# An unread TensorE product per step of the second attention, and a new order of transfers, blocks and page units, in an 8-core decoder layer

## The chip, the cores and the metric

The kernel is one program that runs on the eight cores of one Trainium2 chip at the same time. Each core computes one of the eight prompts and sixteen of the 128 sample sequences; the cores exchange nothing. The metric is the device time of the slowest core in microseconds (us). Five engines of a core work side by side, each through its own list of instructions: TensorE (PE, matrix products into PSUM), VectorE (DVE), ScalarE (ACT), GpSimd (POOL, here only the queue that issues weight and cache transfers) and SyncE (SP, here the queue of the plain loads and stores). They meet only at semaphores.

## What is computed

One decoder layer for two groups that share the weights. Cut to what matters here:

```
h  = x * (1 + scale1) + shift1
p  = h @ w_in        (columns: FoX q,k,v, forget logits, Diff q,k,v, gates A and B)
A: forgetting attention, 8 heads x 64,  logit += c_t - c_s, c = cumsum(log sigmoid f), causal
B: differential attention, 4 heads (q/k halves 64, v 128), ALiBi, (softmax1 - lambda softmax2) V, RMSNorm
m  = sigmoid(gA) * (oA @ w_branch_a) + sigmoid(gB) * (oB @ w_branch_b)
x  = LN(ALPHA * x + gate1 * (m @ w_out))
x  = LN(ALPHA * x + gate2 * SwiGLU(x * (1 + scale2) + shift2))
```

The prompt group is one sequence of 2048 tokens a core. The sample group is 16 sequences of 8 new tokens a core, each of which attends to 2048 past tokens that lie in a paged cache: 16 pages of 128 tokens for each sequence, so 256 pages a core, found through a page table. The cumulated forget values of the past come from a second paged table (`cache_logf_fox`, `clf` in the kernel).

## The kernel before, in words

**Stages of the prompt group.** All engines walk one list, `STEPS`. Phase "1f" (blocks `P1F`) projects Q, K, V of the first attention and the sample group's Q, K, V; "2f" is the first attention (X = 0), 160 steps of one 512-token query chunk, one pair of heads and one 128-token key block; "1d" projects K and V of the second attention, "2d" is the second attention (X = 1), again 160 steps. Phase "3" (32 steps) is gates and branch products, "4" (16 token tiles) is the product with w_out with residual and LayerNorm, "F0" is the gate/up product of the first half of the tokens; a down product, the second half and its down product follow. In the trace, 1f ends near 230 us, 2f runs to 572, 1d to 660, 2d to 999, phase 3 to 1265, phase 4 to 1416, F0 to 1650.

**A step of an attention (L710 to L746, `attend`).** PE computes the scores of step i: two products of 64 rows (L721), one in the upper and one in the lower half of the rows of the array, into a pair of PSUM banks (ring "s", two pairs). ACT exponentiates them (L992 for the first attention, L995 for the second), DVE masks the diagonal block, and PE multiplies by V (L742) for step i - 3. So score products of step i wait until ACT has emptied the pair of step i - 2.

**The page units of the sample group.** The 256 pages are handled in `UNITS` = 64 units of four, put between the steps above. A unit has five parts: `score` (PE, L522, 32 products from four key pages), `biased` (DVE, L1090 and L1092), `exp` (ACT, L889), `values` (PE, L534 and L536, from the four value pages) and `summed` (DVE, L1099 or L1101). `score(u)` waits for `summed(u-1)`, since both use PSUM bank 0, and for each of its four pages. `make_plan` gives each part a planned time and puts it behind the first step whose planned end is not earlier. Planned times are sums of fixed costs in `make_steps` (0.6 + 1.8 for a full step of the second attention, 8.5 for a step of phase 3 or 4, 5.0 for one in F0); they only order the work. Units start at `FIRST_UNIT` (planned 52.4) and end at `LAST_UNIT` (planned 1406.9), evenly spaced: (1406.9 - 52.4) / 64 = 21.16. `exp` stands 5.0 behind `score`, `values` 0.45 of the spacing, 9.5.

**Transfers.** A page is a gather of 0.5 MB (L1600, cast from f32 to bf16) into one of `NP` = 7 slots. Page n may start when `values` has read page n - 7: so of the four pages of unit u + 1, three are fetched after `values(u-1)` and the fourth only when `values(u)` has read its first page. Weights come in 0.5 MB blocks into `NW` = 5 slots (two more for VA) that are freed by "done" events. All of these are issued by POOL in the one fixed list `ORDER`, sorted by planned due time (a page 30 ahead of its score, but not before its slot is planned to be free; a weight block 50 ahead of its use). A transfer whose slot isn't free blocks all that stand behind it. Behind the block QBs 1 POOL also issues two gathers of past forget values into the single buffer `Lst` (`pool_program`, at L1648 and on); the second waits for DVE's event "scan 0", which comes in `past()`, behind phase 1f's blocks QA 0, QA 1 and QBs. `x` transposed (`xpT`) is loaded by SP in 32 slices of 256 KB into eight slots and turned into `hT` by ACT (L930), one 512-token chunk after another in QA 0.

**Phase 4.** For each of 16 tiles PE makes 16 products of 512 columns, DVE adds the residual and takes the moments (L1199, L1201, L1181, L1184), ACT takes the root (L901), DVE inverts it (L1189, L1191), ACT normalizes twice (L910, L912). `exp` of a unit stands in ACT's list behind the tile's normalization.

## Time and profile before

| | |
|---|---|
| three runs | 2079.95 us median, 2074.1 to 2085.33 us |
| the profiled execution | 2037.6 us |
| its span on the slowest core (core 1) | 2036.0 us |
| spans of the eight cores | 1998.2 to 2036.0 us |
| busy share of PE, PE weight loads, DVE, ACT, POOL | 72%, 38%, 37%, 33%, 18% |
| DMA queue of POOL (casting) | 198.75 MB, 64.7% of the 16 engines' span |
| DMA queue of SP | 71.32 MB, 11.4% |
| mean granted TensorE clock of core 1 | 0.837 |

How to read it: the profile is one execution on the slowest core. Engine shares are averages over stages with different limits, so the stretches below matter more than the totals. The DMA share is the mean busy share of the core's 16 DMA engines; packets overlap, so it can pass 1. The granted clock has two levels in this trace, 0.5 (1.2 GHz) and 1.0 (2.4 GHz); a mean between them is a mixture in time. The profiled execution is 2.0% shorter than the median of the timed runs.

### The profile page before, as it was taken

How to read it: one execution, taken by the hardware profiler on the slowest of the kernel's cores; microseconds unless marked ns; L12 is line 12 of the kernel's file. 1: busy time of each engine (PE TensorE's matmuls, PEld its weight loads, DVE VectorE, ACT ScalarE, POOL GpSimd, SP SyncE). 2: the span in 40 equal slices, each digit the busy share in tenths (PEclk: the TensorE clock that was granted, in tenths of full speed). 3: DMA queues.
4: the chain of work that ended last, by engine and by line, in shares of the span. 5: the costliest groups of instructions: out<-in, count | busy, mean ns of one | idle time of the engine just before them, and what ended most of it. 6: DMA issues, size and time to landing. Idle time of an engine off the chain costs nothing.

```text
span 2036.0 us, 33443 instructions; the slowest of 8 cores (1998.2 to 2036.0 us)
## 1 busy us (share of the span) xinstructions
PE 1473.8 (72%) x12656; PEld 782.3 (38%) x12656; DVE 746.8 (37%) x1740; ACT 671.8 (33%) x1016; POOL 365.3 (18%) x406
## 2 busy tenths in 40 slices
PE   0545577686777477777578877465779869799995
PEld 0232234343343244454344443233334434355542
DVE  0231233121222555444233323455213428722287
ACT  0511355565532345555221111346422111211111
POOL 2020112232121011223122222111221210011000
PEclk9867778788888567778698989688889989899998
DMA  9668979999899447678586959788996993454212
GB/s 159 159 100 149 174 131 146 158 171 144 141 163 187 94 85 124 102 122 134 102 150 107 158 100 165 175 202 201 196 166 91 170 159 116 122 65 63 32 63 103
DMA packets 186846, 272.22 MB, mean 134 GB/s; under 512 B 17184, under 2 KB 127680, under 8 KB 186688
## 3 DMA queue, kind: packets, MB, share of 16 engines
q0 software_dynamic: 148544, 198.75, 64.7%
q1 hardware_dynamic: 38144, 71.32, 11.4%
q8 instruction: 104, 1.70, 0.4%
q14 instruction: 54, 0.44, 0.1%
HBM read 430.65 MB, written 36.52 MB: 229 GB/s over the span
## 4 chain that ended last, share of the span: by engine, by line
PE 50%; DMA 21%; DVE 14%; issue 6%; ACT 6%; another core or an unknown queue 1%; POOL 1%; DVEq 1%; SPq 0%; ACTq 0%; POOLq 0%
PE ps L506 32%; DMA rp<-cpool,idx 9%; PE ps L742 5%; PE ps L721 4%; PE ps L650 3%; PE ps L534 2%; DMA wr<-w_ada 2%; PE ps L522 2%; DMA wr<-w_in 2%; ACT r L992 2%; DMA vdp<-r 2%; DMA wr<-w_bb 1%; DMA wr<-w_fu 1%; DVE bnst L1181 1%; DMA r<-xpT 1%
## 5 line engine op out<-in xcount | busy, mean ns | idle before, releaser
L506 PE MATMUL ps<-r,wr 128*128 128x512 bf16 (+1 forms) x3168 | 629.9, 363 | 84.0 <-DMA wr<-w_bb 22.6
L506 PEld LDWEIGHTS ps<-r,wr 128*128 128x128 bf16 x3168 | 293.5, 102 | 403.5 <-issue 142.0
L1600 POOL DMA_INDIRECT rp<-cpool,idx x256 | 247.6, 967 | 1028.1 <-PE ps L536 975.6
L742 PE MATMUL ps<-r 128*128 128x65 bf16 (+1 forms) x2176 | 194.8, 238 | 61.0 <-DVE r L1353 19.6
L992 ACT ACTIVATE r<-ps,biasF 128x512 bf16<-128x512 f32 (+3 forms) x320 | 177.4, 626 | 149.0 <-PE ps L721 107.1
L995 ACT ACTIVATE r<-ps,biasD 128x1024 bf16<-128x1024 f32 (+3 forms) x160 | 153.2, 983 | 145.5 <-PE ps L721 103.0
L721 PE MATMUL ps<-r 64*128 64x512 bf16 (+3 forms) x640 | 140.2, 433 | 75.5 <-ACT r L992 30.7
L742 PEld LDWEIGHTS ps<-r 128*128 128x128 bf16 x2176 | 131.5, 111 | 155.6 <-issue 151.3
L1441 DVE TENSOR_TENSOR r<-ps,r 128x512 bf16<-128x512 f32 x88 | 60.5, 691 | 260.9 <-PE ps L506 226.3
L506 PE MATMUL ps<-rp,r 128*128 128x512 bf16 x704 | 153.4, 381 | 0.0
L1033 ACT ACTIVATE r<-ps 128x512 f32<-128x512 f32 (+1 forms) x110 | 58.3, 533 | 277.7 <-PE ps L506 263.5
L534 PE MATMUL ps<-rp 128*128 128x16 bf16 x2048 | 76.3, 173 | 85.4 <-ACT rp L889 85.1
L522 PE MATMUL ps<-rp 128*128 128x16 bf16 x2048 | 67.6, 171 | 94.3 <-DMA rp<-cpool,idx 69.0
L506 PE MATMUL ps<-wr,r 128*128 128x512 bf16 x392 | 104.3, 428 | 31.7 <-DMA wr<-w_out 16.1
L534 PEld LDWEIGHTS ps<-rp 128*128 128x128 bf16 x2048 | 73.5, 100 | 97.3 <-issue 94.3
L1426 DVE SCALAR_TENSOR_TENSOR r<-r,ps 128x512 f32<-128x512 f32 x64 | 43.6, 687 | 169.6 <-PE ps L506 158.0
L522 PEld LDWEIGHTS ps<-rp 128*128 128x128 bf16 x2048 | 63.5, 99 | 104.7 <-issue 100.1
L506 PEld LDWEIGHTS ps<-rp,r 128*128 128x128 bf16 x704 | 69.1, 98 | 83.4 <-issue 1.4
L1387 DVE TENSOR_TENSOR r<-r,tri_b 128x256 bf16<-128x256 bf16 x128 | 36.0, 291 | 170.7 <-ACT r L992 78.8
L1009 ACT ACTIVATE r<-ps 128x512 f32<-128x512 f32 x64 | 38.1, 596 | 156.5 <-PE ps L506 152.5
L721 PEld LDWEIGHTS ps<-r 64*128 64x128 bf16 x640 | 33.7, 96 | 145.3 <-issue 136.7
L506 PEld LDWEIGHTS ps<-wr,r 128*128 128x128 bf16 x392 | 41.2, 108 | 85.6 <-issue 53.2
(215 smaller groups left out, 1364.6 us busy)
## 6 DMA issues: line engine op xcount, KB each, us to landing
wr<-w_ada POOLq DMA_DIRECT2D x24, 512.0 KB
wr<-w_in POOLq DMA_DIRECT2D x24, 512.0 KB
wr<-w_fg POOLq DMA_DIRECT2D x22, 512.0 KB
wr<-w_fu POOLq DMA_DIRECT2D x22, 512.0 KB
r<-xpT SPq DMA_DIRECT2D x32, 256.0 KB, 8.1
r<-xp SPq DMA_DIRECT2D x16, 512.0 KB
zkeep<-r SPq DMA_DIRECT2D x16, 512.0 KB, 6.3
r<-zkeep SPq DMA_DIRECT2D x16, 512.0 KB, 3.8
```

The lines of the kernel that those rows point to most:

```text
L506: ins = pe.matmul(out, lhsT=l, rhs=r, start=(i == 0), stop=(i == len(pairs) - 1))
L522: ins = pe.matmul(psum[0][:, j * 128 + blk * 16:j * 128 + blk * 16 + 16], lhsT=kpage[n % NP][:, blk * 128:(blk + 1) * 128], rhs=QBD[:, blk ...
L534: pe.matmul(psum[0][:, blk * 16:(blk + 1) * 16], lhsT=vpage[n % NP][:, blk * 128:(blk + 1) * 128], rhs=PTs[u % 2][:, j, blk * 16:(blk + 1) ...
L650: ins = pe.matmul(p_[:, :], lhsT=l, rhs=r, start=(k == 0), stop=(k == 7))
L721: ins = pe.matmul(psum[bank["e", X, i] + x][:, 0:(4 - j0) * 128], lhsT=KT[r0:r0 + 64, ks, kb * 128:(kb + 1) * 128], rhs=QT[r0:r0 + 64, 4 * ...
L742: ins = pe.matmul(out, lhsT=PT[i % NPT][:, x, j * 128:(j + 1) * 128], rhs=V[:, kb, 2 * ks + x if X == 0 else ks, :], start=first, stop=Fal ...
L992: ins = act.activation(out=PT[i % NPT][:, x, j0 * 128:512], in_=sp_[:, x, 0:(4 - j0) * 128], func=AF.Exp, bias=biasF[:, c, kb, 2 * ks + x: ...
L995: ins = act.activation(out=PT[i % NPT][:, :, j0 * 128:512], in_=sp_[:, :, 0:(4 - j0) * 128], func=AF.Exp, bias=biasD[:, c, kb, ks:ks + 1], ...
L1033: act.activation(out=sg[u % 2][:, 0:n], in_=ps("gu", f, c, 0)[:, 0:n], func=AF.Silu).then_inc(*by_act.up("gu", f, c, 0))
L1426: dve.scalar_tensor_tensor(out=gtmp[br], in0=gate[i % 2][br], scalar=1.0, in1=ps("br", f, c, br)[:, :], op0=ALU.add, op1=ALU.mult).then_in ...
L1441: dve.tensor_tensor(out=out, in0=ps("gu", f, c, 1)[:, 0:n], in1=sg[u % 2][:, 0:n], op=ALU.mult).then_inc(*by_dve.up("a", f, c))
L1600: return pool.indirect_dma_start(out=out, out_offset=None, in_=table, in_offset=bass.IndirectOffsetOnAxis(ap=index, axis=0))
```

## The change

1. `P1F` has another order: QA 0, QBs 0, QA 1, QBs 1, KBs 0, KA 0, KBs 1, KA 1, VBs 0, VA 0. `FIRST_UNIT`, the sixth block, is now KA 0 (planned 51.1).
2. The page units are spread over all of the plan but phase 4: spacing (1406.9 - 51.1 - 136) / 64 = 19.06. A unit whose time would lie later than 18 before the end of phase 3 is shifted by 140, behind phase 4. Inside a unit `exp` goes from 5.0 to 9.0, `values` from 9.5 to 14.0 and `summed` from 13.0 to 17.5 behind `score`.
3. The first seven pages get the fixed due time 1.0, which puts them in `ORDER` behind the block KBs 0, ahead of KA 0.
4. The second gather of past forget values has a buffer and a semaphore of its own (`Lst[1]`), so POOL no longer waits for "scan 0".
5. In the second attention each step begins with one more TensorE product, 128 rows x 256 columns, on keys as both operands, into the bank of the step's own scores. Nobody reads it; the score product that follows overwrites it.

By the plan's own arithmetic, the units whose score stands in 2f go from 17 to 19, in 1d from 3 to 4, in 2d from 17 to 18, in phase 3 from 12 to 13, in phase 4 from 7 to 1 (its next to last tile), in F0 from 5 to 6.

```diff
-P1F = [("QA", 0), ("QA", 1), ("QBs", 0), ("QBs", 1), ("KBs", 0), ("KBs", 1), ("VBs", 0), ("KA", 0), ("KA", 1), ("VA", 0)]
+P1F = [("QA", 0), ("QBs", 0), ("QA", 1), ("QBs", 1), ("KBs", 0), ("KA", 0), ("KBs", 1), ("KA", 1), ("VBs", 0), ("VA", 0)]
...
-    gap = (t1 - t0) / UNITS
+    t2, t3 = ends[key["3", 31, 0]], ends[key["4", 15, 0]]
+    gap = (t1 - t0 - (t3 - t2)) / UNITS
     for u in range(UNITS):
         tu = t0 + gap * u
+        if tu > t2 - 18.0:
+            tu += t3 - t2 + 4.0
         place(tu, "score", u)
         place(tu + 3.0, "biased", u)
-        place(tu + 5.0, "exp", u)
-        place(tu + 0.45 * gap, "values", u)
-        place(tu + 0.45 * gap + 3.5, "summed", u)
+        place(tu + 9.0, "exp", u)
+        place(tu + 14.0, "values", u)
+        place(tu + 17.5, "summed", u)
...
-        ORDER.append((max(SCORED[n // 4] - KLEAD, VALUED[(n - NP) // 4] if n >= NP else -1e6), 1, ("page", n)))
+        ORDER.append((max(SCORED[n // 4] - KLEAD, VALUED[(n - NP) // 4]) if n >= NP else 1.0, 1, ("page", n)))
...
-        Lst = r1d[:, 0:1024]; Pf = r1d[:, 1024:2048].rearrange("p (h s) -> p h s", s=128)
+        Pf = r1d[:, 1024:2048].rearrange("p (h s) -> p h s", s=128)
...
+        Lst = [r1d[:, 0:1024], rp[:, o:o + 2048].bitcast(F32)]
...
+                        if X == 1:
+                            pe.matmul(ps("e", X, i)[:, 0:256], lhsT=KT[:, ks, kb * 128:(kb + 1) * 128], rhs=KT[:, ks, 0:256], start=True, stop=True)
                         for x in range(2):
                             r0 = 64 * x
...
-                    dve.wait_ge(lg_got, hf)
+                    dve.wait_ge(lg_got[hf], hf)
...
+                    pool.wait_ge(by_dve, "made")
                     for hf in range(2):
-                        pool.wait_ge(by_dve, "made")
-                        if hf:
-                            pool.wait_ge(by_dve, "scan", 0)
-                        gather(Lst, clf, ptT[:, hf:hf + 1]).then_inc(*lg_got.up(hf, by=16))
+                        gather(Lst[hf], clf, ptT[:, hf:hf + 1]).then_inc(*lg_got[hf].up(hf, by=16))
```

## Rows read from the trace of the kernel before

**Rows 1.** The chain that ended last, summed by line, whole span.
```profile
by line: PE ps L506 32.2%; DMA rp<-cpool,idx 8.6%; issue 6.4%; PE ps L742 5.0%; PE ps L721 3.8%; PE ps L650 2.7%; PE ps L534 2.2%; DMA wr<-w_ada 2.1%; PE ps L522 1.8%; DMA wr<-w_in 1.7%; ACT r L992 1.6%; DMA vdp<-r 1.6%; DMA wr<-w_bb 1.5%; 
```

**Rows 2.** Stretches: window, length, busy us and instructions by engine, clock, DMA share, GB/s.
```profile
60.00:123.00 63.00, 39.67 (x318) 20.45 (x316) 14.88 (x46) 23.70 (x34) 0.18 (x1) 0.87 0.37 107
123.00:177.00 54.00, 12.62 (x90) 9.31 (x90) 6.75 (x17) 3.98 (x9) 14.73 (x16) 0.53 1.08 164
...
230.00:572.00 342.00, 248.31 (x3028) 134.08 (x3028) 84.76 (x239) 195.66 (x361) 83.78 (x88) 0.80 0.91 148
...
660.00:999.00 339.00, 221.28 (x2610) 140.74 (x2610) 161.56 (x571) 161.34 (x177) 64.73 (x68) 0.69 0.69 113
...
1265.00:1416.00 151.00, 78.93 (x720) 42.51 (x721) 74.25 (x156) 67.02 (x78) 21.78 (x23) 0.77 0.86 195
1416.00:1650.00 234.00, 189.25 (x1257) 92.18 (x1256) 67.62 (x117) 60.48 (x82) 53.43 (x62) 0.90 1.03 157
```

**Rows 3.** Timeline of POOL, 50 to 145 us: start, us, instruction, idle before.
```profile
123.01 0.98 POOL L1600 DMA_INDIRECT r<-clf,ptT  x1 [62.83 <-PE ps L678]
```

**Rows 4.** Waits of PE, 0 to 230 us: total us, times, longest.
```profile
PE ps L506 <- DMA wr<-w_in: 31.5, 3, 15.1
...
PE ps L522 <- DMA rp<-cpool,idx: 8.2, 3, 3.1
```

**Rows 5.** DMA queues: packets, MB, share of 16 engines over the span.
```profile
q0 software_dynamic: 148544, 198.75, 64.7%
```

**Rows 6.** Waits of PE in 2f, 2d, 3 (two), 4 (two), F0.
```profile
PE ps L522 <- DMA rp<-cpool,idx: 15.5, 4, 8.1
...
PE ps L522 <- DMA rp<-cpool,idx: 10.4, 4, 8.0
...
PE ps L534 <- ACT rp L889: 21.5, 7, 3.5
...
PE ps L522 <- DMA rp<-cpool,idx: 6.7, 3, 2.6
...
PE ps L534 <- ACT rp L889: 46.1, 6, 10.1
PE ps L506 <- DMA wr<-w_out: 16.1, 1, 16.1
...
PE ps L522 <- DMA rp<-cpool,idx: 14.8, 3, 10.7
```

**Rows 7.** Chain in order of time: a unit's fourth page, issue to landing.
```profile
460.11 17.18 DMA rp<-cpool,idx
...
565.80 5.21 DMA rp<-cpool,idx
...
909.02 6.99 DMA rp<-cpool,idx
```

**Rows 8.** Timeline of phase 4: values of a unit, moments of two successive tiles.
```profile
1317.70 0.36 PE L534 MATMUL ps<-rp 128*128 128x16 bf16 x8 [9.54 <-ACT rp L889]
...
1334.80 0.21 DVE L1184 BATCH_NORM_AGGREGATE stat<-bnst 128x2 f32<-128x12 f32 x1
...
1341.40 0.21 DVE L1184 BATCH_NORM_AGGREGATE stat<-bnst 128x2 f32<-128x12 f32 x1
```

**Rows 9.** Second attention, PE in two stretches: length, PE busy, clock, DMA share, GB/s.
```profile
834.00:844.00 10.00, 7.48 (x132) 1.00 0.59 84
872.00:878.00 6.00, 5.96 (x67) 0.50 0.22 37
```

**Rows 10.** Timeline of the same: full steps at either level.
```profile
842.69 4.13 ACT L995 ACTIVATE r<-ps,biasD 128x1024 bf16<-128x1024 f32 x4 [1.83 <-PE ps L522]
...
875.58 0.61 PE L721 MATMUL ps<-r 64*128 64x512 bf16 x2
876.12 1.05 PE L742 MATMUL ps<-r 128*128 128x129 bf16 x8
877.10 0.61 PE L721 MATMUL ps<-r 64*128 64x512 bf16 x2
```

More of the change, by code:

```diff
@@ L451, in build_program @@
         consts = Count(nc, "constants_landed"); conds = Count(nc, "conditions_landed"); ptabs = Count(nc, "page_table_landed")
-        wfa_got = Count(nc, "wfa_landed"); lg_got = Count(nc, "past_logf_landed")
+        wfa_got = Count(nc, "wfa_landed"); lg_got = [Count(nc, f"past_logf_landed{i}") for i in range(2)]
         x_got = [Count(nc, f"xT_in_slot{i}") for i in range(8)]; xs_got = Count(nc, "xsT_landed")
@@ L460, in build_program @@
         y_out = [Count(nc, f"y_stored{i}") for i in range(3)]; ys_out = Count(nc, "ys_stored"); xs2_got = Count(nc, "xs_landed")
-        every = [filled, by_act, by_dve, by_pool, *w_got, *page_got, wd_got, consts, conds, ptabs, wfa_got, lg_got, *x_got, xs_got, *st_out,
+        every = [filled, by_act, by_dve, by_pool, *w_got, *page_got, wd_got, consts, conds, ptabs, wfa_got, *lg_got, *x_got, xs_got, *st_out,
                  lf_out, ba_got, mod_out, *g_out, g_back, *xt_got, *z_out, bc_got, bc2_got, bcs_got, bcf_got, *zt_got, *y_out,
@@ L1289, in past @@
                 for hf in range(2):
-                    dve.wait_ge(lg_got, hf)
+                    dve.wait_ge(lg_got[hf], hf)
                     if hf:
                         dve.wait_ge(filled, "bias", 0, 1)
-                    L3 = Lst.rearrange("p (r h) -> p h r", h=8)
+                    L3 = Lst[hf].rearrange("p (r h) -> p h r", h=8)
                     for h in range(8):
```

## The prediction, made before the changed kernel ran

> **What bounds the kernel now.** I read the chain of waits first. PE's products hold most of it, but the largest item that isn't PE work is the page gather, 8.6% of the span or 175 us [rows 1]. Then I cut the span into stages [rows 2]: no engine is full anywhere before F0. In both attentions PE is busy 65 to 73%, at a mean clock of 0.69 to 0.80. In phase 4 PE is busy 52%. The DMA engines are at 0.91 in 2f and 1.03 in F0, but at 0.37 from 60 to 123 us and then at 1.08. So the kernel is a PE list that is held up by other things, different ones by stage, and each part of the change must be weighed in its own stage. The third view was PE's waits by stage [rows 4, 6].
>
> **Part 1, the start (gather without its wait, early pages, block order).** POOL stood idle 62.8 us, until DVE had made scan 0, in front of the second forget gather [rows 3]; nothing behind it in the list could be issued. That is why the DMA share is 0.37 before 123 us and 1.08 after [rows 2], and why PE then waits 31.5 us for w_in and 8.2 us for the first pages [rows 4]; of the 31.5, two waits of 15.1 and 11.3 lie behind 123 us. The wait of POOL goes. Cost of one 0.5 MB block: 64.7% of 2036 us over 198.75 MB is 6.6 us a MB, 3.3 us a block [rows 5]. KBs 0 and seven pages move ahead of 123 us: 8 x 3.3 = 26 us of DMA time, and 0.63 x 63 = 40 us were free there [rows 2]. They fit, but they share the engines with the xT slices, for which ACT and PE wait in QA 0: the part that can't be hidden lies between 0 and 17 us, and I take 6. VA 0 must still wait for the end of `past()` and blocks KA 1, VBs and the next pages, but with KBs 0, KA 0 and KBs 1 already landed PE has work meanwhile, which is what the block order is good for; it is costed at nothing, and without that cover VA's two blocks and KA 1 would show as 10 us. Removed: 26.4 + 8.2 + 4.5 (the second gather's flight between the scans, an estimate from its position) = 39. Less 6: **-33**, bounds -15 and -42.
>
> By the Trainium skill ("DMA: Bandwidth & Descriptors", Queues, rings and completion order) each DMA engine round-robins between the queues that have work. By that rule the xT slices would get half of the engines while pages are queued and the start would gain some 22 instead of 33. The trace before has no stretch with both, so it doesn't decide.
>
> **Part 2, the unit's new shape.** `values` moves from 9.5 to 14.0 behind `score`, and the spacing falls from 21.2 to 19.1. So from `values(u)` to `score(u+1)` there are 5.1 planned us where there were 11.6. The fourth page of unit u+1 is fetched only when `values(u)` has begun. Issue to landing it took 5.2, 7.0 and 17.2 us [rows 7]; most are near 7, and the long ones stood behind weight blocks. With 1 us of `values` and 0.8 us for the three other pages, PE now needs it 6 us after its issue. I take a mean lateness of 2.4 us in 2f (lower bound 0.5, all near 7 less what PE would wait for anyway; upper bound 4, DMA share above 1).
> - 2f: 19 x 2.4 = 46, a quarter of it inside waits for ACT and DVE: 35, against 15.5 before [rows 6], so +20; two more units at 2.5 to 3.2 us of PE (nine groups of eight products, 0.36 each at most [rows 8]), +6. Together **+26**. The DMA side agrees: share 0.91 of 342 us plus 8 blocks of 3.3 is 337 us [rows 2, 5], just full.
> - 1d: one more unit, its waits mostly beside the stores that end the phase: **+3**.
> - 2d: the DMA share is 0.69, so 1.9 us each, 18 x 1.9 x 0.75 = 26 less 10.4 [rows 6], less a few us of waits for `exp`, plus one unit: **+15**.
> - Phase 3: the 21.5 us that PE waits for `exp` go [rows 6]. But by the plan's arithmetic six pairs (45/46, 46/47, 49/50, 50/51, 53/54, 54/55) get `values(u)` and `score(u+1)` behind the same step, 3 us apart, where the fourth page is at best 5 and typically 8 us away: 6 x 5 = 30, the seven others 1 each, one more unit 2.5, less 21.5 and 6.7: **+10**.
> - F0: pages 228 to 234 are fetched in phase 4, so F0 fetches the same 21 pages as before; one more `values`, and the shorter distance at a DMA share of 1.03: **+7** on waits of 14.8 [rows 2, 6].
>
> **Part 3, phase 4 without units.** PE waited 46.1 us there for `exp` in six waits, 9.5 in one of them [rows 6, 8]: `exp` stands behind the tile's normalization on ACT, so each unit ties PE to the end of DVE's and ACT's chain, and DVE then waits for the next product. Without a unit two tiles are 6.6 us apart (1334.80 to 1341.40 [rows 8]). 16 x 6.6 = 106. The wait of 16.1 for w_out falls, since WO 2 and WO 3 stand behind one page instead of four, by three blocks to 6. 106 + 6 = 112 against 151 [rows 2]: **-39**. What is late next is DVE itself (4.6 us of work and a round trip to ACT in each tile). If PE, less dense, ran the whole phase at 1.2 GHz, a tile would be 7 to 8 us and the gain 20; that is the lower bound, 50 the upper.
>
> **Part 4, the unread product.** 160 products of 256 columns. At 2.4 GHz that is 0.11 us each, at 1.2 GHz 0.21 (eight of 129 columns take 1.05 [rows 10], less their drain). At the high level a full step is bound by ACT: four exponentials in 4.13 us, 1.03 each [rows 10], with PE busy 75% even with a unit inside [rows 9], so the product costs nothing there. At the low level PE is busy 5.96 of 6.00 us [rows 9] and a step takes 1.52 (875.58 to 877.10 [rows 10]): there the product adds 0.2. The mean clock in 2d is 0.69 [rows 2], that is 38% of the time high and 62% low. If the denser PE kept the clock high, a PE-bound step would go from 1.52 to 1.03. Not all steps are PE-bound; of the 96 full ones, 60 at the low level, some 30. Bounds: +20 (no change of clock, and the products also behind DVE's stalls) to -40 (2d wholly high, full steps that stand in mixtures too). I take a clock near 0.8, which turns some 25 of them (25 x 0.5 = 12) against 4 us of added product: **-8**.
>
> A rule of the Trainium skill speaks against this product ("TensorE: Matmul & The Clock Gate", Part 3, The mechanism): a weight load overlaps a running product only when their row groups differ. A full-row product in front of the two 64-row ones takes that overlap away, and by it the sum would be 160 x 0.1 = 16 worse. The trace shows the pair running side by side (0.61 us for both [rows 10]), no full-row product in front of it.
>
> **Sum.** -33 + 26 + 3 + 15 + 10 + 7 - 39 - 8 = -19. On the profiled execution: 2037.6 - 19 = 2019. The three runs have a median of 2080, 2% above it; I carry the difference over: 2080 - 19 = **2061 us**.
>
> **Rivals.**
> - A, the fourth page decides (slower). One mechanism: `values` so close to the next `score` that PE waits on every gather, in all stages but phase 4. Over 62 units my sum holds 135 us of such waits; each further 0.3 us of mean lateness costs 19, so it decides from a mean of 2.5 us. At 3.3, as when the long landings of rows 7 become common at a denser DMA queue, it is +55: 2116. For it: 2f is just full. Against: when PE waits, the queue empties. 0.14.
> - B, the clock doesn't rise. 2d is 20 slower instead of 8 faster: 2061 + 28 = 2089, within or just below the slower bound. For it: at the low level PE is already busy 99% [rows 9] and the clock did stay low. 0.14.
> - C, the clock stays high through 2d: -40 instead of -8, 2029. For it: each step gets a sixth more columns (256 on 1544), at the high level too. 0.13.
> - D, the start and phase 4 don't do what they say: xT is slowed by the pages as much as the later waits shrink (-15), and phase 4 runs at the low clock (-20). 2061 + 18 + 19 = 2098, slower by under 1%. 0.09.
>
> **How the numbers follow.** The sum as it stands has 0.50, with its own range 2035 to 2085. 0.5% is 10 us, about what a measurement of this kernel can tell from no change. Faster by more: 0.50 x 0.85 + 0.13 + 0.14 x 0.4 = 0.61 and some of A's and D's milder ends, 0.64. Slower by more: A 0.12, B 0.03, D 0.05, the sum's tail 0.03, so 0.22. Between: 0.14. The range leaves out the far half of A and the best tenth: 2010 to 2102.
>
> **What would show it.** POOL's wait before the second forget gather is gone and the first product of 2f comes near 190 instead of 223. PE's waits for pages in 2f and phase 3 grow from 15.5 and 6.7 to about 45 and 35, and the line waiting is always the fourth page. Phase 4 is 112 us with moments 6.6 apart. 2d's granted clock rises above 0.75; if it doesn't, part 4 is wrong. If the page waits grow past 200 us in all, A holds; if 2f starts later than 205, part 1 is wrong.

## The result, and the profile after

The changed kernel takes **2141.9 us** (median of four runs, 2140.5 to 2163.0). The kernel before, run beside it, takes 2077.0 us. The ratio is 1.037 with a 95% interval of 1.019 to 1.055: slower by 3.7%, where 0.9% faster was predicted. 2141.9 lies outside the range 2010 to 2102. The profiled execution took 2142.6 us, its span on core 1 is 2141.0 us.

In some executions the cores of one die (cores 0 to 3, or 4 to 7) are granted a lower mean clock and end later; the medians below hold such executions and the plain ratios leave them out, and "by undisturbed dies" stands for a ratio of die spans (the median of a die's four cores, averaged over the executions in which its mean clock was above 0.81), first of cores 0 to 3, then of cores 4 to 7.

First the page of the kernel after: the queue and the chain, then one group (line, busy us and mean ns of one, idle us before it and who ended most of it).

```profile
q0 software_dynamic: 148544, 198.75, 58.9%
...
PE ps L510 37%; DMA rp<-cpool,idx 15%; PE ps L748 5%; PE ps L727 3%; PE ps L654 3%; DMA wr<-w_ada 2%; DMA r<-xpT 2%; PE ps L526 2%; PE ps L538 2%; ACT r L998 1%; DMA wr<-w_fu 1%; DMA wr<-w_in 1%; SPq L1749 1%; DMA r<-xp 1%; DVE bnst L1187 1%
...
L526 PE MATMUL ps<-rp 128*128 128x16 bf16 x2048 | 71.3, 171 | 264.4 <-DMA rp<-cpool,idx 152.4
```

The same wait of `score` over the span of the kernel before (PE's waits: total us, times, longest):

```profile
PE ps L522 <- DMA rp<-cpool,idx: 69.0, 21, 10.7
```

The gathers moved the same 198.75 MB in slightly less engine time (58.9% of 2141 is 1261 us, against 1317 [rows 5]). Still their share of the chain went from 8.6% [rows 1] to 15%. Pages cost no more; they are waited for more. The unit's `score` (L526 here, L522 before) stood 264 us in front of its products, 152 of it for a page.

Next the stretches of the kernel after, with the columns of [rows 2]: three at the start, then 2f, 2d, phase 3, phase 4 and F0.

```profile
60.00:90.00 30.00, 12.71 (x48) 5.50 (x48) 7.90 (x43) 16.69 (x22) 9.58 (x10) 0.89 1.07 237
90.00:123.00 33.00, 8.72 (x23) 3.07 (x24) 0.69 (x1) 9.68 (x13) 0.00 (x0) 0.56 0.78 163
123.00:167.00 44.00, 30.96 (x296) 20.65 (x295) 18.22 (x55) 6.05 (x12) 1.84 (x2) 0.73 0.20 27
239.00:601.00 362.00, 258.28 (x3129) 139.90 (x3129) 89.42 (x249) 194.64 (x362) 87.44 (x92) 0.80 0.87 148
702.00:1059.00 357.00, 237.88 (x2859) 150.35 (x2860) 156.07 (x547) 161.20 (x177) 72.09 (x76) 0.75 0.60 109
1075.00:1360.00 285.00, 218.98 (x1827) 111.79 (x1825) 86.59 (x154) 50.27 (x93) 63.37 (x63) 0.87 0.67 115
1360.00:1511.00 151.00, 81.67 (x414) 36.82 (x413) 76.88 (x153) 61.27 (x78) 12.69 (x14) 0.79 0.65 157
1511.00:1787.00 276.00, 220.15 (x1348) 103.05 (x1347) 66.88 (x113) 56.57 (x76) 57.05 (x66) 0.84 0.93 150
```

In 2f and 2d the DMA engines are idler than before (0.91 to 0.87, 0.69 to 0.60), and yet PE waits more for pages. So it isn't that the engines are full: a page is asked for too shortly before it is needed. The early transfers are there (1.07 from 60 us), but the hole of 0.37 [rows 2] has only moved: 0.20 from 123 to 167 us.

Each stage from one marker instruction to the next (first `hT`, first and last exponential of each attention, first and last sigmoid of phase 3, first SiLU of F0, DVE's first instruction of the down product), core 1 of both kernels, in us:

| stage | before | after | difference | predicted |
|---|---|---|---|---|
| conditioning | 52.8 | 60.4 | +8 | 0 |
| 1f | 177.8 | 178.3 | +1 | -33 |
| 2f | 339.1 | 362.2 | +23 | +26 |
| 1d | 102.8 | 100.5 | -2 | +3 |
| 2d | 313.5 | 357.2 | +44 | +15 - 8 |
| 2d to 3 | 18.5 | 15.9 | -3 | 0 |
| phase 3 | 256.3 | 284.7 | +28 | +10 |
| phase 4 | 176.6 | 151.0 | -26 | -39 |
| F0 | 246.9 | 275.9 | +29 | +7 |
| rest | 351.7 | 354.8 | +3 | 0 |

The differences add up to 105 us, what lies between the two profiled executions; against the medians it is 65. (The conditioning isn't touched: it is 50 to 63 us from core to core in both kernels.) Core 1 stands for the others: on the mean of all eight cores 1f differs by +2, 2f by +28, 1d by +10, 2d by +45, phase 3 by +30, phase 4 by -30 and F0 by +30, and only 1d looks otherwise than in the table (core 1 had the longest 1d before). The waits of PE show what stands in each stage. The kernel after, 0 to 239 us, 2f, 2d, phase 3, phase 4, F0 in this order; total us, times, longest:

```profile
PE ps L510 <- ACT r L936: 29.9, 3, 14.6
PE ps L526 <- DMA rp<-cpool,idx: 12.0, 2, 7.5
PE ps L510 <- DMA wr<-w_in: 12.0, 1, 12.0
...
PE ps L526 <- DMA rp<-cpool,idx: 35.0, 13, 8.0
...
PE ps L526 <- DVE rv L1107: 39.3, 10, 7.2
PE ps L526 <- DMA rp<-cpool,idx: 30.0, 7, 12.2
...
PE ps L526 <- DMA rp<-cpool,idx: 36.1, 8, 7.9
PE ps L526 <- DVE rv L1107: 13.3, 8, 2.5
...
PE ps L510 <- DVE r L1205: 21.5, 5, 14.4
...
PE ps L510 <- DMA wr<-w_out: 13.4, 1, 13.4
...
PE ps L526 <- DMA rp<-cpool,idx: 22.2, 5, 7.8
PE ps L526 <- DVE rv L1107: 9.7, 3, 6.4
```

Against [rows 4, 6] three things are to be seen. The page waits are two to three times as long in the attentions (35.0 against 15.5, 30.0 against 10.4) and five times in phase 3 (36.1 against 6.7). The waits for `exp` in phase 3 and 4 are gone, as was wanted (85.1 us over the span before, under 4 now). And there is a wait that hardly stood in the kernel before: `score` on DVE's `summed` (L1105, L1107), 86.4 us over the span, where the kernel before had 16.2. In 2d it is the largest. On all eight cores the page waits of `score` are 66 to 106 us before and 152 to 185 after, those for `summed` 10 to 16 and 79 to 87.

How that wait comes about stands in the timeline of the kernel after, at the end of a query chunk in 2d (start us, us, instruction, idle time before it):

```profile
710.83 0.55 DVE L1359 TENSOR_TENSOR r<-ps,small 128x384 f32<-128x384 f32 x1
...
718.84 0.69 DVE L1383 TENSOR_TENSOR r<-r,gsub 128x512 bf16<-128x512 f32 x1
...
719.84 0.42 DVE L1107 TENSOR_TENSOR rv<-ps,rv 128x256 f32<-128x256 f32 x1
720.55 0.60 PE L526 MATMUL ps<-rp 128*128 128x16 bf16 x17 [7.16 <-DVE rv L1107]
```

DVE runs the chunk's whole closing chain, some 9 us almost without a gap, and `summed` is behind it in the same list. In the plan `summed` is 17.5 behind its `score` and the next `score` comes at 19.1: 1.6 planned us of slack, where the kernel before had 21.2 - 13.0 = 8.2.

### The profile page after: what moved, and what is told of

Read it like the earlier page. It is cut to its first block, busy times and chain, and to the rows that moved or that the text cites. A ratio compares the mean times of both kernels' runs of the same rounds, so it can differ in the third digit from the quotient of the medians.

```text
span 2141.0 us, 33771 instructions; the slowest of 8 cores (2120.0 to 2141.0 us)
## 1 busy us (share of the span) xinstructions
PE 1536.8 (72%) x12816; PEld 801.5 (37%) x12816; DVE 750.5 (35%) x1740; ACT 657.2 (31%) x1006; POOL 366.6 (17%) x406
## 3 DMA queue, kind: packets, MB, share of 16 engines
q0 software_dynamic: 148544, 198.75, 58.9%
## 4 chain that ended last, share of the span: by engine, by line
PE 54%; DMA 24%; DVE 11%; issue 5%; ACT 3%; SPq 1%; DVEq 1%; POOL 0%; another core or an unknown queue 0%; ACTq 0%; POOLq 0%
PE ps L510 37%; DMA rp<-cpool,idx 15%; PE ps L748 5%; PE ps L727 3%; PE ps L654 3%; DMA wr<-w_ada 2%; DMA r<-xpT 2%; PE ps L526 2%; PE ps L538 2%; ACT r L998 1%; DMA wr<-w_fu 1%; DMA wr<-w_in 1%; SPq L1749 1%; DMA r<-xp 1%; DVE bnst L1187 1%
## 5 line engine op out<-in xcount | busy, mean ns | idle before, releaser
L510 PE MATMUL ps<-r,wr 128*128 128x512 bf16 (+1 forms) x3168 | 652.4, 371 | 84.1 <-ACT r L936 29.9
L510 PEld LDWEIGHTS ps<-r,wr 128*128 128x128 bf16 x3168 | 299.0, 104 | 419.5 <-issue 184.5
L526 PE MATMUL ps<-rp 128*128 128x16 bf16 x2048 | 71.3, 171 | 264.4 <-DMA rp<-cpool,idx 152.4
L748 PE MATMUL ps<-r 128*128 128x65 bf16 (+1 forms) x2176 | 189.1, 234 | 47.3 <-DVE r L1346 12.1
L510 PE MATMUL ps<-rp,r 128*128 128x512 bf16 x704 | 169.5, 409 | 0.0
L526 PEld LDWEIGHTS ps<-rp 128*128 128x128 bf16 x2048 | 63.2, 99 | 281.3 <-issue 280.0
L727 PE MATMUL ps<-r 64*128 64x512 bf16 (+3 forms) x640 | 134.1, 415 | 15.0 <-ACT r L998 13.3
L510 PE MATMUL ps<-wr,r 128*128 128x512 bf16 x392 | 104.3, 428 | 49.8 <-DVE r L1205 21.5
L1653 POOL DMA_DIRECT2D wr<-w_fu x22 | 19.7, 897 | 473.9 <-PE ps L510 408.6
```

The costliest lines, as they stand in the source:

```text
L510: ins = pe.matmul(out, lhsT=l, rhs=r, start=(i == 0), stop=(i == len(pairs) - 1))
L526: ins = pe.matmul(psum[0][:, j * 128 + blk * 16:j * 128 + blk * 16 + 16], lhsT=kpage[n % NP][:, blk * 128:(blk + 1) * 128], rhs=QBD[:, blk ...
L727: ins = pe.matmul(psum[bank["e", X, i] + x][:, 0:(4 - j0) * 128], lhsT=KT[r0:r0 + 64, ks, kb * 128:(kb + 1) * 128], rhs=QT[r0:r0 + 64, 4 * ...
L748: ins = pe.matmul(out, lhsT=PT[i % NPT][:, x, j * 128:(j + 1) * 128], rhs=V[:, kb, 2 * ks + x if X == 0 else ks, :], start=first, stop=Fal ...
```

## The experiments

Ratios are to the kernel before on the same chip, with 95% intervals. "Over all runs" marks a ratio from the logarithms of every run of both kernels. The profiled executions are of different chips and of their slowest cores, so where cores differ I give the mean of the eight.

### 1. Which half of the unit's new shape costs?

The old offsets in the changed kernel:

```diff
-        place(tu + 9.0, "exp", u)
-        place(tu + 14.0, "values", u)
-        place(tu + 17.5, "summed", u)
+        place(tu + 5.0, "exp", u)
+        place(tu + 9.5, "values", u)
+        place(tu + 13.0, "summed", u)
```

> The changed kernel with exp, values and summed 5.0, 9.5 and 13.0 behind score as before, all else changed. If the compressed tail of the unit costs (86 us of waits for summed and 152 for pages, against 16 and 69 before, less 81 us of exp waits that went), it falls by 60 to 90 us, to 2050 to 2080. If the denser spacing of 19.1 costs by itself, it falls by under 30.

Measured: 2104.7 us, ratio 1.016 [1.005, 1.027]. That gives back 37 of the 65 us, between the two cases of the expectation. On the slowest cores 2d goes from 357 to 329; on the mean of the eight cores 2d is 24 shorter, 2f 12 and phase 3 8. Phase 4 (152) and F0 (276) stay as they were.

The spacing of 19.1 beside phase 4 alone, in the kernel before, at the old offsets:

```diff
-    gap = (t1 - t0) / UNITS
+    t2, t3 = ends[key["3", 31, 0]], ends[key["4", 15, 0]]
+    gap = (t1 - t0 - (t3 - t2)) / UNITS
...
+        if tu > t2 - 18.0:
+            tu += t3 - t2 + 4.0
```

> The kernel before with the units spread over all but phase 4 (spacing 19.1), offsets 5.0, 9.5, 13.0, nothing else. If the denser spacing costs by itself, phase 4 is 25 us shorter and 2f, phase 3 and F0 together 50 to 60 us longer: 2076 + 29 = 2105. If the denser spacing is harmless and phase 4's gain is real, 2076 - 30 = 2046.

The offsets alone, in the kernel before, at the spacing of 21.2:

```diff
-        place(tu + 5.0, "exp", u)
-        place(tu + 0.45 * gap, "values", u)
-        place(tu + 0.45 * gap + 3.5, "summed", u)
+        place(tu + 9.0, "exp", u)
+        place(tu + 14.0, "values", u)
+        place(tu + 17.5, "summed", u)
```

> The kernel before with exp, values, summed 9.0, 14.0, 17.5 behind score at the old spacing of 21.2: 7.2 planned us from values to the next score instead of 11.7, 3.7 from summed instead of 8.2. If the late tail costs by itself, +15 to +35, to about 2100; if it costs only together with the spacing of 19.1, 2076 within 10, or faster by what the exp waits (85 us) were worth.

Measured: spacing alone 2113.1, ratio 1.031 [1.018, 1.044]; offsets alone 2112.2, ratio 1.029 [1.022, 1.035]. Either half makes the kernel slower by itself, and each by more than its expectation said (medians +46 and +45 us, where +29 and at most +35 stood). Waits of PE over the span, spacing alone (whose `score` is L525), then offsets alone:

```profile
PE ps L525 <- DMA rp<-cpool,idx: 131.3, 34, 13.9
PE ps L537 <- ACT rp L892: 28.9, 17, 8.3
PE ps L525 <- DVE rv L1104: 21.5, 8, 4.4
```

```profile
PE ps L522 <- DMA rp<-cpool,idx: 71.2, 28, 7.0
PE ps L534 <- ACT rp L889: 67.7, 9, 25.2
PE ps L522 <- DVE rv L1101: 37.3, 16, 6.3
PE ps L522 <- DVE rv L1099: 22.1, 7, 6.6
```

They don't split cleanly. The spacing makes page waits (69 to 131 us here, 100 to 172 from core to core) and takes the gain of phase 4 (152, where 177 stood before), but F0 goes to 280 and phase 3 to 275. The offsets make the waits for `summed` (16 to 59). They make page waits too: the 71 us of this core are the least of the eight, and on the five cores 0 to 3 and 6 the page waits are 123 to 148 us, where the kernel before has 66 to 106. (On cores 4 to 7 a part of `score`'s idle time is put down to "issue" and not to a page, 15 to 49 us; with it every core of this run has 115 to 148.) With units still in phase 4 the offsets make that stage 214 instead of 177, while F0 stays at 246. The two ratios together are 6.0%; the 38 us (1.8%) that the offsets cost in phase 4 are not there once the units have left it, and 4.2% is near the 3.7% of the whole.

### 2. Is `summed` what 2d lacks?

```diff
-        place(tu + 17.5, "summed", u)
+        place(tu + 15.0, "summed", u)
```

> The changed kernel with summed at 15.0 instead of 17.5 behind score, one planned us behind values. If the waits of score for summed cost time of their own, they fall from 86 us to under 40 and the whole by 25 to 45 us, to about 2105. If PE would then only stand at the fourth page instead, which it needs at nearly the same moment, the whole falls by under 15.

```profile
PE ps L526 <- DMA rp<-cpool,idx: 157.9, 41, 11.6
PE ps L526 <- DVE rv L1107: 28.3, 11, 5.4
```

Measured: 2142.4 us, ratio 1.036 [1.027, 1.045], the same time as the kernel after. The wait for `summed` fell from 86 to 34 us and nothing came of it in the whole: 2d is 348 and 2f 371 on this core, 343 and 365 on the mean of the eight, where the kernel after has 351 and 361. Two waits stand at the same place, and with the later one shortened PE stands at the other.

### 3. Is it the fourth page?

The fourth group of key products reads the third page's keys, so that `score` needs three pages; the fourth is waited for ahead of `values`. The outputs of the sample group lack the keys of the fourth page.

```diff
-                    pe.wait_ge(page_got[n % NP], n)
+                    m = n if j < 3 else n - 1
+                    pe.wait_ge(page_got[m % NP], m)
...
-                        ins = pe.matmul(psum[0][:, j * 128 + blk * 16:j * 128 + blk * 16 + 16], lhsT=kpage[n % NP][:, blk * 128:(blk + 1) * 128],
+                        ins = pe.matmul(psum[0][:, j * 128 + blk * 16:j * 128 + blk * 16 + 16], lhsT=kpage[m % NP][:, blk * 128:(blk + 1) * 128],
...
+                    pe.wait_ge(page_got[n % NP], n)
```

> The changed kernel, but each unit's fourth score is made with the third page's keys (the fourth page's keys are left out of the scores), and the fourth page is waited for in values. All transfers stay. If PE's waits for the fourth page are what costs, they fall from 154 us to under 30 and the whole by 60 to 100 us, to about 2060. If PE would stand there anyway, at summed or because the DMA engines are full, the whole falls by under 30.

```profile
PE ps L527 <- DVE rv L1109: 67.4, 24, 7.1
PE ps L527 <- DMA rp<-cpool,idx: 40.7, 20, 4.5
```

Measured: 2078.3 us against 2067.0 for the kernel before, 1.005 over all runs [0.996, 1.014], 1.010 and 1.009 by undisturbed dies. So all of the loss but about 1% goes with that one wait. The page waits that are left, 41 us where under 30 was expected, are for the first three pages. Phase 3 is 254.5 and F0 254.1, each within 8 us of what it was before the change; 2d is still 343 on this core (320 on core 0), where `summed` is waited for. On the mean of the eight cores the edit takes 31 us from phase 3, 21 from F0, 22 from 2d, and only 3 from 2f (361 to 358, 333 before): there the fourth page isn't what makes the stage longer. And in F0 the granted clock is back at 0.91.

That kernel leaves work out. The same wait can be taken away with all the work in, by an eighth page buffer; the room comes from keeping one copy each of two scratch tiles.

```diff
-NW, NP = 5, 7
+NW, NP = 5, 8
...
-        PTs = [rp[:, o + i * 512:o + i * 512 + 512].rearrange("p (j c) -> p j c", c=128) for i in range(2)]; o += 1024
-        tmpS = [rp[:, o + i * 1024:o + (i + 1) * 1024].bitcast(F32) for i in range(2)]
+        PTs = [rp[:, o:o + 512].rearrange("p (j c) -> p j c", c=128)] * 2; o += 512
+        tmpS = [rp[:, o:o + 1024].bitcast(F32)] * 2
...
-                        if n >= 2:
-                            act.wait_ge(filled, "pv", n - 2)
+                        if n >= 1:
+                            act.wait_ge(filled, "pv", n - 1)
...
-                        if u >= 2:
-                            dve.wait_ge(by_act, "sexp", u - 2)
+                        if u >= 1:
+                            dve.wait_ge(by_act, "sexp", u - 1)
```

So `exp` and `biased` now wait for the unit before, and no longer for the one before that. The order in which pages and weights are issued moves a little too, as a page's slot is planned to be free earlier.

Alone, in the kernel before:

> The kernel before with eight page slots instead of seven (the room comes from single buffers for a unit's biased scores and exponentials, which score's wait for summed makes enough). The fourth page is then fetched a unit earlier. PE's wait for pages falls from 69 us to under 25. If PE's waits there are on the path, 2076 - 30 = 2046; if the plan's distance already hides them behind other work, within 10 of 2070.

With the new spacing and the new offsets (start and product as in the kernel before):

> Eight slots with the changed units (spacing 19.1 beside phase 4, offsets 9.0, 14.0, 17.5), block order, gathers, first pages as before the change and no product. If the fourth page is what made the changed units slow, this is at 2142 - 60 = 2080 or below, with waits for pages under 50 us and waits for summed still at 80. If summed costs just as much once the page is there, it stays above 2110.

With the new spacing and the old offsets:

> Eight slots with the changed spacing and the old offsets (5.0, 9.5, 13.0). Without eight slots this was 2113, 46 above before. If the distance to the fourth page is all that was wrong with leaving phase 4 out, phase 4 keeps its 25 us, F0 and phase 3 come back to 250 and 258 us, and the whole is 2045, faster than before. If the DMA engines are too full at a spacing of 19.1, F0 stays near 275 and the whole above 2075.

Waits of PE in the second of these (new spacing and offsets, eight buffers):

```profile
PE ps L525 <- DVE rv L1104: 93.3, 26, 15.3
PE ps L525 <- issue: 40.4, 47, 2.6
PE ps L525 <- DVE rv L1102: 17.3, 10, 2.9
PE ps L525 <- DMA rp<-cpool,idx: 17.3, 10, 3.4
```

Measured against 2097.9 on the same chip, as medians, over all runs, and by undisturbed dies:

| eight buffers | us | over all runs | by undisturbed dies |
|---|---|---|---|
| alone | 2058.7 | 0.977 [0.964, 0.991] | 0.991, 0.988 |
| new spacing and offsets | 2090.5 | 0.996 [0.982, 1.011] | 1.014, 1.005 |
| new spacing alone | 2093.0 | 0.994 [0.977, 1.012] | 1.012, 0.998 |

With eight buffers the unit's new shape costs 0.5 to 1.4% against the kernel before, where with seven the whole change cost 3.7%. Waits for pages are 17 to 71 us from core to core, or 52 to 72 with what stands under "issue", where the kernel after has 152 to 185; F0 is 256 instead of 276 and phase 3 260 instead of 285. 2d stays at 349 on this core, now for `summed` (111 us over the span). The result lies between the two cases of its expectation (2080 and 2110). Against eight buffers alone the new shape still costs 2.4% and 1.7% by undisturbed dies, so the eighth buffer doesn't make it harmless.

The third of these missed its forecast of 2045. Phase 4 is 151 us, F0 came back to 250 as said, phase 3 to 267 instead of 258, and the whole stayed long: against eight buffers alone it is 2.1% and 1.0% longer by undisturbed dies (two executions). On the mean of the eight cores 2f is 14 us longer, 1d 8, 2d 10, phase 3 18 and F0 10, with page waits of 38 to 122 us. So the denser spacing costs by itself even when a page is asked for a unit earlier.

Eight buffers alone were run once more, on another chip, for an interval:

> The kernel before with eight page buffers instead of seven (one scratch buffer each for the scores' and the transposed values' temporaries pays for the room), once more for an interval. If the page buffer is what the fourth page of a step waits for (theory: a page buffer comes free too late, and the fourth page's landing sets the end of its score), the ratio to the kernel before stays under 1: 0.97 to 0.99, with the waits for pages of PE at 45 us or so where they were 69. If the first look at it was the spread of two chips' runs alone (rival), the ratio is 0.995 to 1.005.

```profile
PE ps L522 <- DMA rp<-cpool,idx: 22.4, 12, 5.0
PE ps L522 <- DVE rv L1101: 10.5, 5, 4.0
```

Measured: 2061.6 us against 2078.5, 0.990 over all runs [0.977, 1.003]. Alone this run falls between the two theories, and its interval reaches no change. Both chips together (the mean of their two log ratios) give 0.983 [0.975, 0.992]; by undisturbed dies the ratio is 0.988 and 0.991 here, and 0.991 and 0.988 on the first chip. So by the closer comparison the kernel before with eight buffers is the fastest kernel of this study, by about 1% under the kernel before. The page waits, 66 to 106 us from core to core before, are 18 to 59 here.

### 4. The start

The second forget gather's own buffer, alone, in the kernel before:

```diff
-                        if hf:
-                            pool.wait_ge(by_dve, "scan", 0)
-                        gather(Lst, clf, ptT[:, hf:hf + 1]).then_inc(*lg_got.up(hf, by=16))
+                        gather(Lst[hf], clf, ptT[:, hf:hf + 1]).then_inc(*lg_got[hf].up(hf, by=16))
```

> The kernel before with the second forget gather's own buffer alone; order of blocks and pages as before. POOL's 62.8 us wait goes, but the blocks behind it are KBs 1 (free only when QA 0 is done) and then the pages. If removing the wait is worth what the prediction said without the early pages' harm to xT, 1f ends 15 to 25 us sooner and the whole is 2076 - 20 = 2056. If the hole in the DMA queue only moves behind the wait of VA 0, as the trace after the change suggests, 1f ends under 10 us sooner.

Measured: 2068.8 us against 2067.0, 0.998 over all runs [0.986, 1.011]. 1f is 168 us, 10 shorter than core 1 before and 7 shorter than core 4 of that trace, 5 to 6 shorter on the mean of the eight cores. No difference is left at the end that these runs can tell (0.997 and 1.000 by undisturbed dies).

The early pages, moved behind the block KBs 1, past the slices of `x` transposed:

```diff
-        ORDER.append((max(SCORED[n // 4] - KLEAD, VALUED[(n - NP) // 4]) if n >= NP else 1.0, 1, ("page", n)))
+        ORDER.append((max(SCORED[n // 4] - KLEAD, VALUED[(n - NP) // 4]) if n >= NP else 26.0, 1, ("page", n)))
```

> The changed kernel with all of the first seven pages behind the block KBs 1, which is free only when QA 0 is done and so the xT slices have landed. They then fly while DVE works on the forget values, where the DMA share was 0.20 (123 to 167 us). If the early pages starved xT, PE's wait for hT falls from 38 to under 20 us and 1f is 15 to 25 us shorter than 178: about 2142 - 18 = 2124. If the start is bound by the sum of its transfers whatever their order, 1f stays within 8 us of 178.

Measured: 2146.0 us against 2097.9 on that chip (the kernel before was 1% slower there than on the chip of the result), 1.026 over all runs [1.006, 1.046]. 1f is 154.8 us on core 0 and 165.8 on core 7, where the kernel after has 171.8 and 170.4; the mean of the eight cores is 159 against 176. PE's wait for `hT` is 18.9 and 20.1 us on these cores, where it was 39.2 and 36.5. So the early pages cost 17 us in 1f on the mean, as this expectation said. The forecast of 2124 for the whole didn't come. Whether the 17 us come through to the end stays open: the interval holds 1.037 as well.

The first pages with the key that they had before the change:

```diff
-... if n >= NP else 1.0, 1, ("page", n)))
+... if n >= NP else -1e6), 1, ("page", n)))
```

> The changed kernel with the first seven pages' due time as before (behind KA 0, and so behind QA 0). If the early pages starve the slices of xT in QA 0 (PE waited 29.9 us for hT there after the change), QA 1 starts some 20 us sooner, 2f's first product comes 15 to 25 us sooner than at 239 us, and the whole is 2141 - 20 = 2121. If the start was late for another reason (block order, the ada weights), it stays at 2141 within 5.

Measured: 2172.3 us, ratio 1.049 [1.035, 1.062]. The edit isn't what the expectation took it for: only pages 4 to 6 went behind VA 0's wait, pages 0 to 3 stayed ahead of KA 0. Its profiled execution has a mean clock of 0.75 on all cores, where the kernel after has 0.83, so its stages can't be compared, and its times overlap those of the kernel after. It decides nothing.

### 5. The unread product

```diff
-                        if X == 1:
-                            pe.matmul(ps("e", X, i)[:, 0:256], lhsT=KT[:, ks, kb * 128:(kb + 1) * 128], rhs=KT[:, ks, 0:256], start=True, stop=True)
```

> The changed kernel without the unread product. If the shape of the units costs the time (waits of score for summed and for the fourth page), this stays within 20 us of the changed kernel's 2141, either side: about 2145, with 2d's clock back near 0.69. If the product itself is what costs, it falls by 40 us or more, to 2100 or below.

Measured: 2145.7 us, ratio 1.039 [1.030, 1.048], where the kernel after has 1.037. The product costs and brings nothing that these times can tell. 2d on core 7, without the product and then with it:

```profile
709.00:1060.00 351.00, 223.22 (x2695) 144.07 (x2695) 156.39 (x547) 161.17 (x178) 72.54 (x76) 0.69 0.62 111
```

```profile
697.00:1047.00 350.00, 229.58 (x2796) 145.20 (x2796) 160.50 (x566) 156.03 (x170) 69.69 (x74) 0.76 0.63 113
```

The mean granted clock rises from 0.69 to 0.76 and the stage has the same length; the mean of 2d over the eight cores is 347 us without the product and 351 with it.

## Why the prediction was wrong, point by point

By the mean of the eight cores the sum missed 35 us at the start, 38 in 2d (product included), 23 in F0, 20 in phase 3, 9 in phase 4, 7 in 1d and 2 in 2f.

**The start (-33, measured +1).** The failed step is "they fit, but they share the engines with the xT slices", a term put at 6 us. It measures 17 (experiment 4), the upper end of what the prediction allowed. The wait of 62.8 us [rows 3] is gone and the pages are issued early, as forecast. Timeline of POOL in the kernel after:

```profile
66.78 1.03 POOL L1606 DMA_INDIRECT r<-clf,ptT  x1 [8.65 <-DVE rp L1262]
68.08 0.98 POOL L1606 DMA_INDIRECT rp<-clf,ptT  x1 [0.27 <-issue]
...
126.98 1.86 POOL L1646 DMA_DIRECT2D wr<-w_in  x2 [48.46 <-PE ps L510]
167.24 1.49 POOL L1644 DMA_DIRECT2D r<-w_in  x2 [38.40 <-ACT r L966]
```

Behind the conditioning PE's longest wait is now for `hT` (29.9 us up to 239 us against 15.8 in the same view of before), since ACT gets the xT slices late behind seven gathers. The second miss is "VA 0 must still wait", costed at nothing: POOL stands 48.5 and then 38.4 us again, first for a weight slot that PE must free, then for VA 0's wait, the DMA share there is 0.20, and a wait of 12.0 for w_in and of 12.0 for pages is left. The early start was spent on a list that is held up at its next waits. By the Trainium skill ("DMA: Bandwidth & Descriptors", Queues, rings and completion order) queues that have work take turns at an engine; the grown wait for `hT` agrees with it in direction. Its size doesn't come out of equal shares: by them a gain of some 22 us was to be left, and none is. Of the 39 us that the sum removes, the second forget gather's own buffer gives 5 to 6 in 1f when it stands alone (experiment 4).

**2f (+26, measured +23).** The size was right, and the page waits go from 15.5 to 35.0 (+20) as the sum had it. That this is what makes the stage longer isn't borne out. Experiment 1 divides it otherwise: spacing alone has 352 and offsets alone 360 there, so the offsets do nearly all of it by themselves and the spacing over half: what they add isn't a sum. With offsets alone PE waits only 8.9 us for pages in 2f on that core (and 25.1 under "issue"). And without the wait for the fourth page 2f is still 358 us on the mean of the cores, against 361 with it and 333 before. The agreement of +26 with +23 is partly luck; what holds 2f in its place stays open.

**2d (+15 for the units, measured +44 with the product).** The step that failed is the list of what waits. The sum had one wait, for the fourth page, and left out that `score(u+1)` also waits for `summed(u)`, though the description of the unit says so. With 1.6 planned us between them, DVE's closing chain of 9 us is enough to make it late: 39.3 us in ten waits. The page waits came to 30.0, where the forecast took 26; that term was right. Together they are 69 us. By experiments 1 and 2 the two waits cover each other: the old offsets gave back 28 us in 2d, but an earlier `summed` alone 9, and the fourth page's wait alone 22 on the mean of the cores.

**Phase 3 (+10, measured +28).** The fourth page's term has the right size: 30 + 7 in the sum, 36.1 measured, and 31 us of the stage go with that wait in experiment 3. The `exp` waits did go (21.5). What the sum left out is `summed` again, which came in their place with 22 us (13.3 and 8.9).

**F0 (+7, measured +29).** A mis-sized term: PE waits 22.2 for pages instead of 14.8, and 11 for `summed`. The chain that ended last in the kernel after shows the landings in this stage (start us, us from issue to landing):

```profile
1539.94 13.57 DMA rp<-cpool,idx
...
1633.69 8.64 DMA rp<-cpool,idx
```

All five of this stage in the chain, 7.8 to 13.6 us, are above the "near 7" of [rows 7]. That spacing alone makes 280 of it and offsets alone 246 says that it is the density of the units; that eight buffers make it 256 says that it is when the fourth page's buffer comes free. The granted clock of the stage fell too, from 0.92 to 0.84, which the forecast didn't have, and PE's busy time grew from 203.6 to 220.0 us. Experiment 3 shows which came first: with the fourth page's wait taken away and the same products to do, the clock is 0.91 again and PE busy 208.4. The other cores have it too: their clock in F0 is 0.84 to 0.87 in the kernel after and 0.90 to 0.91 in that one. So the wait costs twice, once as idle time and once as slower products, some 12 us on this core and 3 on the mean of the eight. That second part stood in no term of the sum.

**Phase 4 (-39, measured -26).** The tiles themselves are faster than forecast: 5.7 us apart, 8.4 at every fourth, against 6.6. Missed was the start of the phase. The chain and timelines of the kernel after:

```profile
1364.76 1.01 POOL L1606 DMA_INDIRECT rp<-cpool,idx  x1 [0.27 <-issue]
...
1372.35 10.63 SPq L1749 DMA_DIRECT2D gbc<-ln1b  x1
...
1400.81 0.69 DVE L1560 TENSOR_SCALAR r<-r 128x1024 f32<-128x1024 f32 x1 [38.79 <-DMA gbc<-ln1b]
...
1403.51 1.86 PE L510 MATMUL ps<-wr,r 128*128 128x512 bf16 x4 [14.37 <-DVE r L1205]
...
1420.30 0.21 DVE L1190 BATCH_NORM_AGGREGATE stat<-bnst 128x2 f32<-128x12 f32 x1
1426.02 0.21 DVE L1190 BATCH_NORM_AGGREGATE stat<-bnst 128x2 f32<-128x12 f32 x1
```

Seven page gathers, the first at 1364.8, follow each other 1.2 us apart just when SP loads the constants of the LayerNorm and the residual tiles; DVE waits 38.8 us for the last constant, where it waited 15.9 before, and PE has used up its PSUM banks and stands 14.4. On every core of every kernel whose units leave phase 4 DVE's wait is 32 to 47 us, on every core of those whose units stay 14 to 26. The wait for w_out was put at 6 and is 13.4. The prediction counted seven pages fetched in phase 4 and gave them no price there. That these gathers are the cause is argued from the order in time; no run moved them alone.

**The product (-8, measured 0).** The failed step is "turns some 25 of them": a higher clock was to shorten steps that PE bounds. Its own test, a clock above 0.75 in 2d, lies at the edge (0.75 on core 1, 0.76 on core 7, against 0.69). The full-row products don't slow the pair behind them: the two score products have a mean of 463 ns with the product and 504 without it (the form of 512 columns, 222 records each, core 1 and core 7), and the clock alone would make 504 x 0.69 / 0.75 = 464 of it, an estimate. The rule of the Trainium skill on the overlap that such a product takes away ("TensorE: Matmul & The Clock Gate", Part 3, The mechanism) would have made it 16 us worse; no run here shows that. On the mean of the cores 2d is 4 us longer with the product, the added work that the sum had; its gain of 12 didn't come, since PE's steps wait for pages, `summed` and DVE. Rival B's price (+20) didn't come either.

**The rivals.** A named the right side and part of the mechanism, the fourth page in all stages but phase 4, at 0.14 and 2116 us. Its sign for page waits, more than 200 us, was not reached (152); the 86 us for `summed` were missing from it. The range left out the far half of A, and there the time lies. A's price stood on a mean lateness of 3.3 us a unit; 152.4 us over its 62 units are 2.5 (152 to 185 us over the cores, 2.5 to 3.0), near the 135 us that the sum itself held. So A comes near the time without its price being right. Of D the first half came, beyond its price (+1, where it had -15), the second didn't: phase 4 has a clock of 0.79. C didn't come.

The prediction's own marks, in short: POOL's wait is gone (right), the first product of 2f near 190 (wrong, 237.5), page waits of 45 and 35 in 2f and phase 3 (35 and 36), phase 4 at 112 (wrong, 151), moments 6.6 apart (5.7), page waits past 200 us (152), 2f starting later than 205 ("part 1 is wrong": so it was).

**What stays open.** Why the kernel before is so much shorter on some cores: on the chip of experiment 5 the median cores of its two dies take 2053 and 2015 us, those of the changed kernel without the product 2134 and 2130. The slowest core thus sees the smaller part of the loss, which fits medians that are 65 us apart where the profiled executions are 105. What the start costs in the whole is open too: its two experiments moved 1f, but not the median beyond their intervals. And so is 2f.

## What to carry to other kernels

When a periodic unit is packed closer, list every wait between its last part and the next unit's first (buffer, bank, data), and the slack of each in the plan, not the one that the profile shows today; here two waits had 1.6 and 5.1 planned us of slack, and easing the first alone showed nothing, because PE then stood at the second. A buffer that comes free one part too late is cheaper cured by one more buffer (about 1% here, by taking room from second copies of scratch tiles) than by moving the parts around it. A wait in a stage that PE fills can cost more than its length, if the granted clock falls with it. And transfers taken out of one stage go to the next idle place of the queue, where they can meet loads that an engine needs at once.

## What the runs showed of the hardware

- The granted clock can rise without any gain: 0.69 to 0.75 and 0.76 in 2d, the score products 8% shorter, the stage as long.
- Waits of PE brought the clock down: 0.92 to 0.84 in F0, and back to 0.91 in the kernel that leaves out the fourth page's wait, PE's busy time there going from 203.6 to 220.0 and back to 208.4 us on the slowest cores (3 us between the last two on the mean of the eight).
- A full queue isn't needed for PE to wait long for a gather of 0.5 MB: at a DMA share of 0.60 in 2d the gathers on the chain took 5.3 to 6.9 us from issue to landing, one 15.4, and PE waited up to 12.2 us.
- A small load of SP may suffer under gathers of POOL: one of LayerNorm constants was waited for 38.8 us instead of 15.9 when seven gathers were issued beside it. That the gathers are the cause is argued, not shown. For the larger slices of `x` transposed it is shown (experiment 4).
